# Other tile lengths, and the helper changes that go with them, in a hybrid decoder layer

**Trace summary.** One profiled execution on the slowest core, in us unless ns is written; L12 is line 12 of the kernel. 1 busy time (PEld: TensorE's weight loads), 2 busy tenths in 40 slices (PEclk: granted clock), 3 DMA queues, 4 the chain that ended last, 5 costly groups with the idle time before them and its releaser, 6 DMA issues.

```text
span 3014.6 us, 47371 instructions; the slowest of 8 cores (3010.9 to 3014.6 us)
## 1 busy us (share of the span) xinstructions
PE 2978.7 (99%) x17124; PEld 1675.4 (56%) x17124; DVE 2396.4 (79%) x2479; ACT 784.2 (26%) x1027; POOL 317.0 (11%) x604
## 2 busy tenths in 40 slices
PE   8999999999999999999999999999999999999998
PEld 5755567675444444444444444445664445457776
DVE  4579995899999538999987327999998269999343
ACT  3221233412113314112123214112123131124313
POOL 1101011111001000000001000001111000011110
PEclk9999999999999999999999999999999999999999
DMA  9985499989547566547746567456985554649874
GB/s 184 161 181 97 75 169 166 191 144 191 90 67 133 95 143 134 86 68 151 154 77 132 93 122 147 75 84 106 199 141 93 101 113 72 100 73 170 164 117 94
DMA packets 111538, 373.13 MB, mean 124 GB/s; under 512 B 11856, under 2 KB 14032, under 8 KB 111312
## 3 DMA queue, kind: packets, MB, share of 16 engines
q0 software_dynamic: 86400, 277.91, 57.3%
q1 hardware_dynamic: 24768, 92.02, 10.2%
q10 hardware_dynamic: 144, 0.17, 0.0%
HBM read 614.37 MB, written 33.55 MB: 215 GB/s over the span
## 4 chain that ended last, share of the span: by engine, by line
PE 92%; DVE 3%; issue 3%; ACT 1%; DMA 1%; DVEq 0%; ACTq 0%; POOLq 0%
PE ps L1025 91%; DVE acc L1382 1%; PE ps L978 1%; DVE uT L1366 1%; DVE ff L1452 0%; DVE region L1458 0%; DMA wslot<-wpack 0%; DMA hT<-xT 0%; PE ps L988 0%; DVE abuf L1373 0%; DVE region L1442 0%; ACT acc L1203 0%; ACT L1137 0%; ACT rs L1142 0%; ACT rs L1137 0%
## 5 line engine op out<-in xcount | busy, mean ns | idle before, releaser
L1025 PE MATMUL ps<-uT,wslot 128*128 128x480 bf16 (+2 forms) x11168 | 1975.1, 338 | 14.6 <-DVE abuf L1373 6.0
L1025 PEld LDWEIGHTS ps<-uT,wslot 128*128 128x128 bf16 x11168 | 1093.7, 98 | 877.1 <-issue 21.1
L1382 DVE SCALAR_TENSOR_TENSOR acc<-abuf,vecs_sb,acc 128x960 f32<-128x960 f32 (+2 forms) x1200 | 1220.6, 1063 | 17.6 <-ACT acc L1173 4.3
L1025 PE MATMUL ps<-region,wslot 128*128 128x480 bf16 (+2 forms) x4072 | 718.7, 337 | 1.9 <-DVE region L1458 1.9
L1502 POOL DMA_DIRECT2D wslot<-wpack x600 | 316.8, 528 | 2662.3 <-PE ps L1025 2626.3
L1025 PEld LDWEIGHTS ps<-region,wslot 128*128 128x128 bf16 x4072 | 398.2, 98 | 312.2 <-issue 2.6
L1045 ACT ACTIVATE ff<-ps 128x960 f32<-128x960 f32 (+2 forms) x198 | 172.4, 871 | 854.5 <-PE ps L1025 854.4
L1257 DVE TENSOR_TENSOR region<-ff,ps 128x960 bf16<-128x960 f32 (+2 forms) x220 | 219.8, 999 | 86.6 <-PE ps L1025 84.5
L1025 PE MATMUL ps<-acc,wslot 128*128 128x480 bf16 (+2 forms) x1632 | 276.9, 328 | 0.6 <-DVE acc L1481 0.4
L1025 PEld LDWEIGHTS ps<-acc,wslot 128*128 128x128 bf16 x1632 | 159.1, 98 | 111.7 <-issue 2.7
L1336 DVE TENSOR_TENSOR rs<-rs,fs 128x960 f32<-128x960 f32 (+2 forms) x122 | 125.2, 1026 | 35.8 <-ACT fs L1114 35.8
(11 more groups left out here) (89 smaller groups left out, 929.5 us busy)
## 6 DMA issues: line engine op xcount, KB each, us to landing
wslot<-wpack POOLq DMA_DIRECT2D x400, 512.0 KB, 6.2
wslot<-wpack POOLq DMA_DIRECT2D x160, 352.0 KB, 4.3
region<-xT SPq DMA_DIRECT2D x32, 480.0 KB, 9.4
hT<-xT SPq DMA_DIRECT2D x12, 960.0 KB, 21.3
h<-hT SPq DMA_DIRECT2D x12, 960.0 KB, 8.7
hT<-h SPq DMA_DIRECT2D x12, 960.0 KB, 6.7
outT<-hT SPq DMA_DIRECT2D x12, 960.0 KB, 14.4
wslot<-wpack POOLq DMA_DIRECT2D x40, 256.0 KB, 6.1
```

Of the source, the lines that this page charges most:

```text
L1025: last = pe.matmul(ps[:, h * BANK:h * BANK + n], lhsT=lhs, rhs=rhs[:, h * n:(h + 1) * n], start=(k == 0), stop=(k == nk - 1))
L1382: dve.scalar_tensor_tensor(out=a, in0=ab_at(m, j, k, TL[m]), scalar=vcol(V_ADW + j * CA + k), in1=a, op0=ALU.mult, op1=ALU.add).then_inc(m ...
```

**Old kernel.**

| | before |
|---|---|
| time, median of 3 runs | 3015.85 us (3014.83 to 3017.79) |
| the profiled execution's own time; its span | 3016.14 us; 3014.6 us |
| TensorE (PE) busy, matmuls | 2978.7 us, 17,124 |
| VectorE (DVE) busy | 2396.4 us |
| ScalarE (ACT) busy | 784.2 us |
| taps (DVE, L1382) | 1200 operations, 1220.6 us |
| weight loads' DMA queue (q0) | 277.91 MB, 57.3% of 16 engines' span |
| a 512 KB weight load, issue to landing | median 6.2 us over the span; longest between 35 and 160 us: 19.2 us |
| PE waiting for one weight load | 4.5 us, once (the first) |
| granted TensorE clock, mean of the core | 0.996 to 0.998 |

**Reference program.**

```
D_MODEL, BATCH, SEQ, D_FF, CONV_A, CONV_B = 1024, 8, 4096, 2816, 31, 3
def swiglu(x, w_gate, w_up, w_down):
    return (silu(x @ w_gate) * (x @ w_up)) @ w_down

h = h + 0.5 * swiglu(rmsnorm(h, ffn1_norm), ffn1_w_gate, ffn1_w_up, ffn1_w_down)
u = rmsnorm(h, mix_norm)
a_val, a_gate, b_B, b_C, b_x, g_a, g_b = split(u @ w_in)      # seven times 1024 columns
a = causal_depthwise_conv(a_val * sigmoid(a_gate), a_dw_w) + a_dw_b    # 31 taps
y_a = silu(layernorm(a, a_ln_g, a_ln_b)) @ a_w_out
y_b = (b_B * causal_depthwise_conv(b_C * b_x, b_conv_w)) @ b_w_out     # 3 taps
h = h + (sigmoid(g_a) * y_a + sigmoid(g_b) * y_b) @ w_o
h = h + 0.5 * swiglu(rmsnorm(h, ffn2_norm), ffn2_w_gate, ffn2_w_up, ffn2_w_down)
return rmsnorm(h, final_norm)
```

**Change tried.** The tiles become 512, 1024, 1024, 1024 and 512. A tile of 512 is one PSUM bank, and has one matmul per weight block in place of two. Six weight slots take the place of eight, and two slots for the mixers' gates that of three. Alongside: two of the four pieces of the first tile's input are loaded from ScalarE's queue; the first norm adds fewer squares on VectorE and more on TensorE; the bf16 part of a sum is read as the upper half of its float32 words, so that the ScalarE copy falls away; the last tile's final part is cut into 272 and 240; the scheduler's priorities and estimates differ; the idle matmuls ahead of the first product come in other groups. Hunks that only follow from these are left out.

```diff
@@ -13,7 +13,7 @@
 D = 1024
 KC = 8
 SEQ = 4096
-TL = [576, 960, 960, 960, 640]
+TL = [512, 1024, 1024, 1024, 512]
 NT = len(TL)
 TOFF = [sum(TL[:t]) for t in range(NT + 1)]
 TMAX = max(TL)
...
@@ -38,10 +38,10 @@
 V_BCW = V_ADW + 8 * CA
 NV = V_BCW + 8 * CB
 
-NW = 8
+NW = 6
 NFF = 2
 NFS = 4
-NTH = 3
+NTH = 2
 NCX = 2
 NAB = 3
 
...
@@ -68,13 +68,17 @@
 PRE = (0, LQ)
 
 DIRECT = {("W", _t): 1 for _t in range(NT)}
-DIRECT.update({("x", 0): 2, ("W", LT - 1): 2, ("W", LT): 2, ("Y", LT): 2})
+DIRECT.update({("x", 0): 4, ("W", LT - 1): 2, ("W", LT): 2, ("Y", LT): 2})
 
 LN_OWN = {LT: 2}
 
+SQ_PRIO = {(n, _t): 1 for n in "xMY" for _t in range(NT) if (n, _t) != ("x", 0)}
+
 DVE_SQ = (4, 5, 6, 7)
 
 HALVED = (4, 5, 6, 7)
+PART = (272, 240)
+PART_AT = (0, 272)
 
 
 
...
@@ -158,6 +162,8 @@
 
     LAT = {"pe": 0.28, "act": 0.25, "dve": 0.2, "sp": 8.0}
     LOAD = 1.28
+
+    EARLY = {("W", 1): 0.0, ("W", 2): 0.0, ("W", 3): 1.2}
     TABLE = {"silu": "sigmoid", "aact": "sigmoid", "tha": "sigmoid", "thb": "sigmoid", "thc": "sigmoid",
              "ln": "log", "ex": "log", "yln": "log", "yex": "log", "yld": "log", "wld": "log"}
 
...
@@ -265,6 +271,8 @@
                 s = max(now, r)
                 if pool is self.stats and self.unscaled and s <= now + 0.7:
                     return s, pool, i
+                if pool is self.stats and s <= now + self.EARLY.get(pool[i][0][1:], -1.0):
+                    return s, pool, i
                 if pool is self.side and s <= now + 0.01 and self.side_due(pool[i][0]):
                     return s, pool, i
                 if pool is self.main and best is not None and best[1] is self.side and s <= best[0] + 0.3:
...
@@ -451,13 +464,12 @@
             on_dve = square(n, t, k)[0] == "sv"
             o.add("dve" if on_dve else "act", square(n, t, k), dve_us(t) if on_dve else act_us(t),
                   [src(k)] + list(behind) + (rs_freed_by((n, t)) if k == 0 else []),
-                  ring="fs" if k and (n, t) != ("x", 0) else None,
+                  SQ_PRIO.get((n, t), 0), ring="fs" if k and (n, t) != ("x", 0) else None,
                   until=("st", n, t) if direct(n, t, k) else ("sum", n, t, k))
         ns = KC - DIRECT.get((n, t), 0)
         for k in range(1, ns):
             o.add("dve", ("sum", n, t, k), dve_us(t), [square(n, t, k), ("sq", n, t, 0) if k == 1 else ("sum", n, t, k - 1)], prio)
-        o.add("act", ("hi", n, t), act_us(t), [("sum", n, t, ns - 1)], ring="fs", until=("st", n, t))
-        o.add("dve", ("lo", n, t), dve_us(t), [("hi", n, t)], prio)
+        o.add("dve", ("lo", n, t), dve_us(t), [("sum", n, t, ns - 1)], prio, ring="fs", until=("st", n, t))
         o.add("pe", ("st", n, t), pe_ns(2 * (2 + KC - ns), t), [("lo", n, t)] + [square(n, t, k) for k in range(ns, KC)])
         o.stats.append([("st", n, t)])
         o.add("act", ("ln", n, t), act_us(t), [("st", n, t)])
...
@@ -526,25 +539,25 @@
                 o.add("dve", ("sum", "Y", t, k), dve_us(t), [("sq", "Y", t, k), ("sq", "Y", t, 0) if k == 1 else ("sum", "Y", t, k - 1)], 2)
         o.add("act", ("yld", 0), 1.5, [("silu", q, FC - 1)])
         for h in range(2):
+            share = PART[h] / t_all
             for d in HALVED:
-                o.add("pe", ("dh", d, h), pe_ns(11, t))
+                o.add("pe", ("dh", d, h), pe_ns(22, t) * share)
                 o.main.append([("dh", d, h)])
-                o.add("dve", ("rh", d, h), dve_us(t) / 2, [("dh", d, h)])
+                o.add("dve", ("rh", d, h), dve_us(t) * share, [("dh", d, h)])
                 own = direct("Y", t, d)
-                o.add("act", ("yq", d, h), act_us(t) / 2, [("rh", d, h), ("yld", 0)], ring="fs",
+                o.add("act", ("yq", d, h), act_us(t) * share, [("rh", d, h), ("yld", 0)], ring="fs",
                       until=("yst", h) if own else ("ys", d, h))
                 if not own:
-                    o.add("dve", ("ys", d, h), dve_us(t) / 2, [("yq", d, h), ("sum", "Y", t, d - 1) if d == first else ("ys", d - 1, h)], 1)
-            o.add("act", ("yhi", h), act_us(t) / 2, [("ys", KC - 1 - DIRECT["Y", t], h)], ring="fs", until=("yst", h))
-            o.add("dve", ("ylo", h), dve_us(t) / 2, [("yhi", h)], 1)
-            o.add("pe", ("yst", h), pe_ns(2 + DIRECT["Y", t], t), [("ylo", h)] + [("yq", d, h) for d in HALVED if direct("Y", t, d)])
+                    o.add("dve", ("ys", d, h), dve_us(t) * share, [("yq", d, h), ("sum", "Y", t, d - 1) if d == first else ("ys", d - 1, h)], 1)
+            o.add("dve", ("ylo", h), dve_us(t) * share, [("ys", KC - 1 - DIRECT["Y", t], h)], 1, ring="fs", until=("yst", h))
+            o.add("pe", ("yst", h), 2 * pe_ns(2 + DIRECT["Y", t], t) * share, [("ylo", h)] + [("yq", d, h) for d in HALVED if direct("Y", t, d)])
             o.stats.append([("yst", h)])
-            o.add("act", ("yln", h), act_us(t) / 2, [("yst", h)])
-            o.add("act", ("yex", h), act_us(t) / 2, [("yln", h)])
+            o.add("act", ("yln", h), act_us(t) * share, [("yst", h)])
+            o.add("act", ("yex", h), act_us(t) * share, [("yln", h)])
             for k in range(KC):
-                o.add("act", ("yg", k, h), act_us(t) / 2, [("yq", k, h) if k in HALVED else ("sq", "Y", t, k)], 1)
+                o.add("act", ("yg", k, h), act_us(t) * share, [("yq", k, h) if k in HALVED else ("sq", "Y", t, k)], 1)
             for c in range(4):
-                o.add("dve", ("yf", c, h), dve_us(t), [("yex", h), ("yg", 2 * c, h), ("yg", 2 * c + 1, h)], 3)
+                o.add("dve", ("yf", c, h), 2 * dve_us(t) * share, [("yex", h), ("yg", 2 * c, h), ("yg", 2 * c + 1, h)], 3)
                 o.add("sp", ("yo", c, h), 3.3, [("yf", c, h)])
 
     def x_norm(t, q):
...
@@ -864,11 +876,12 @@
             return psum[group[ev] % 4]
 
         def ps3(ev):
-            n = TL[tile_of(ev)] // 2
-            return in_slot(ev)[:].rearrange("p (h n) -> p h n", h=2)[:, :, 0:n]
+            b = banks(tile_of(ev))
+            return in_slot(ev)[:, 0:b * BANK].rearrange("p (h n) -> p h n", h=b)[:, :, 0:TL[tile_of(ev)] // b]
 
         def two(ap):
-            return ap.rearrange("p (h n) -> p h n", h=2)
+
+            return ap.rearrange("p (h n) -> p h n", h=1 if ap.shape[-1] <= BANK else 2)
 
         def a_f(f, t):
             return region[:, (f % FH) * TL[t]:(f % FH + 1) * TL[t]]
...
@@ -924,8 +937,15 @@
             return uT[0][:, k, 0:n] if q == 0 else acc_lo(k, UNITS[q][0])[:, 0:n]
 
         def half(ap, h):
-            n = TL[LT] // 2
-            return ap[:, h * n:(h + 1) * n]
+            return ap[:, PART_AT[h]:PART_AT[h] + PART[h]]
+
+        def upper(ap):
+
+            return ap.bitcast(BF16).rearrange("p (n two) -> p n two", two=2)[:, :, 1]
+
+        def summed(n, t):
+
+            return (ls[0] if n == "L0" else ls[1] if n == "L1" else rs[RS_OF[n, t]])[:, 0:TL[t]]
 
         def pair(d, t, c):
             a = KC * TOFF[t] + 2 * c * TL[t]
...
@@ -944,19 +964,20 @@
 
             pe.wait_ge(s_init, 1)
             warm(8)
-            pe.wait_ge(*done("pu", 0, 0))
-            warm(6)
+            for k in range(0, KC, 2):
+                pe.wait_ge(*done("pu", 0, k))
+                warm(6)
             for ev in pe_seq:
                 kind, t = ev[0], tile_of(ev)
-                n, ps, g = TL[t] // 2, in_slot(ev), group[ev]
+                n, ps, g = TL[t] // banks(t), in_slot(ev), group[ev]
                 if g >= 4 and takes_slot(ev):
                     pe.wait_ge(*done(*psum_freed_by(freed_last(slot_seq[g - 4]))))
                 if kind == "yst":
                     h = ev[1]
+                    n = PART[h]
                     pe.wait_ge(*done("ylo", h))
-                    pe.wait_ge(*done("yhi", h))
-                    pe.matmul(ps[:, 0:n], lhsT=ones[:], rhs=fs_hi(("yhi", h), n), start=True, stop=False)
-                    pe.matmul(ps[:, 0:n], lhsT=ones[:], rhs=fs_lo(("yhi", h), n), start=False, stop=False)
+                    pe.matmul(ps[:, 0:n], lhsT=ones[:], rhs=upper(half(rs[RS_OF["Y", t]], h)), start=True, stop=False)
+                    pe.matmul(ps[:, 0:n], lhsT=ones[:], rhs=fs_hi(("ylo", h), n), start=False, stop=False)
                     for k in range(KC - DIRECT["Y", t], KC):
                         pe.wait_ge(*done("yq", k, h))
                         last = pe.matmul(ps[:, 0:n], lhsT=ones[:], rhs=fs_hi(("yq", k, h), n), start=False, stop=(k == KC - 1))
...
@@ -964,8 +985,7 @@
                     continue
                 if kind == "st":
                     pe.wait_ge(*done("lo", *ev[1:]))
-                    pe.wait_ge(*done("hi", *ev[1:]))
-                    parts = [fs_hi(("hi",) + ev[1:], TL[t]), fs_lo(("hi",) + ev[1:], TL[t])]
+                    parts = [upper(summed(*ev[1:])), fs_hi(("lo",) + ev[1:], TL[t])]
                     for k in range(KC - DIRECT.get(ev[1:], 0), KC):
                         pe.wait_ge(*done(*square(*ev[1:], k)))
                         parts.append(square_at(ev[1], t, k))
...
```

(73 more changed lines are left out.)

**After the run.** Slower: a run takes 1.0% more time than it did.

The changed kernel takes 3046.64 us (median of 4 runs, 3045.94 to 3051.08) against 3016.05 us: a ratio of 1.0103, interval [1.0091, 1.0115]. It is 30.6 us slower.

What follows compares the result with a forecast made beforehand. TensorE bound (busy 2978.7 of 3014.6 us). Gains of about 12 us (8.4 matmuls, 2 to 3 end, 1 to 2 start) against 5 us of waits and 1 us for VectorE and gate slot gave 3009 us, range 2999 to 3027.

Steps and rivals of the forecast that it cites:

- The matmuls: TensorE: same columns in about 3,370 fewer matmuls, each costing some 2.5 ns beyond its columns, gives back 8.4 us.
- The ends: Before the first and behind the last matmuls: 1 to 2 us gained at the start, 2 to 3 at the end.
- the lead swallows most of each excess; I put down 5 us of new waits in all: Small tiles' weight stream: five slabs ahead, some 17 us, hide most excess transfer time; 5 us of new waits remain.
- The sentence for the other side: Small tiles: transfers fall behind in all four stages, each losing 6 to 8 us, ending near 3030 us; slower had 0.29.
- the term: The forecast's 5 us of new waits, from the weight stream's 3.3 us per 512 KB slab against 3.45 us of matmuls.
- The rival: six slots for eight: Lead theory of the experiments: six weight slots hand out a load too late, and eight would hide it; no chance given.
- VectorE and the gate slots: Large tiles' taps, 19 us more on VectorE from 64 more columns, and the lost gate slot: left at 1 us.

**Why the prediction was wrong.**

**The main cause.** The kernel became 30.6 us slower (3046.6 against 3016.05 us) because in a tile of 512 positions the weight loads and the other transfers together take about as long as the matmuls, or longer. Every tile passes over all weights once, and in the last tile's mixers they cost 6.24 us of all 16 DMA engines per MB, with the new tiles as with the old. In that stage the engines worked 121 us on transfers, 100 of them on weights, and the matmuls come to 112; the stage took 124 us. Before, at 640 positions, they worked 130 us in the same stage, and it took 143 us, nearly all of it matmuls. Two runs show that it is the bytes: with half of each weight load left out the changed kernel took 3004.8 us, and with one eighth left out 3019.5 us, with all else as it was. With half the bytes TensorE lost 21 us between its first and its last matmul, where the changed kernel lost 67 and the kernel before 26.

**The matmuls: right.** The forecast was 8.4 us from some 3,370 fewer matmuls at 2.5 ns each above their columns. Measured: 215.8 ns at 512 columns, and 2954 us for all of them where it had been 2962. The Trainium skill, "TensorE: Matmul & The Clock Gate", section "Back-to-back issue gap", gives N/2.4 + 2.5 ns as the gap of an isolated matmul; the trace agrees for a sustained stream with its weight loads (259.00 us for 1,200). The same section has 131 ns as the sustained spacing at 512 columns; here it is 215.8, and the measurement decides.

**The ends: at the start the size came out, by luck; at the end it was too much.** 1 to 2 us were forecast at the start and 2 to 3 at the end. The first product starts at 21.1 us instead of 18.2: ScalarE's first work now waits for a small vector load that takes 10.03 us in between the input's pieces, and idle matmuls follow until 21.1 us. But from there on TensorE has its full clock of 2.4 GHz; before, its first product ran at 1.2 GHz. The granted clock is the third number from the end, first before, then after:

```profile
18.00:24.00 6.00, 5.81 (x25) 3.73 (x26) 3.03 (x4) 0.68 (x1) 0.54 (x2) 0.50 1.09 182
...
21.00:35.00 14.00, 14.00 (x66) 6.30 (x65) 8.50 (x14) 4.40 (x6) 1.59 (x3) 1.00 1.03 162
```

From its first product to 35 us TensorE lost 5.5 us before and nothing now, so that by then the changed kernel was some 2.5 us ahead: about the size that was forecast, but mostly by the clock, which the forecast had not named. (It stands as a smaller loss in the 41 us below.) Behind the last matmul the profiled core took 7.1 us instead of 8.0. With the tiles and slots put back and all other edits kept, the kernel took 3013.2 us: 2 us gained at most (ratio 0.9982 to 1.0003), not 4.

**The wrong step: "the lead swallows most of each excess; I put down 5 us of new waits in all".** The shortage itself had been read from the stages, and rather high: 135 us of transfer in 122 us of the last tile's FFN1, and 125 in 107 of its mixers. The engines then worked 126 us in an FFN1 of 134, and 121 in mixers of 124. But the five slabs ahead did not swallow it. They are 17 us between the issue of a load and its use, and the landing comes out of these: 6 us where the engines had room, but up to 18.4 us in that FFN1 and 20.2 in those mixers, where the previous tile's output was stored and, in FFN1, the tile's input loaded at the same time. Before, seven slabs were 27 to 30 us. It was not that short stages followed each other: FFN1 of the two small tiles lost 7.6 and 12.0 us, though the stage behind each had room (DMA share 0.66 and 0.53). TensorE's loss between its first and its last matmul rose from 26 to 67 us. That is 41 us where 5 stood in the sum: 41 lost, 8.4 gained, about 2 lost by the later first product and the shorter end together, is 34.6 us in the profiled execution (span 3049.2 against 3014.6). The sentence for the other side had the right cause, counted four stages at 6 to 8 us and stopped at 3030 us; all six stages of the small tiles lost, 3.6 to 12.1 us each (before, 0 to 4.2).

**What the term had left out.** It was worked out for the weight loads alone. TensorE's waits for these were 22.8 us in 20 waits. A second part came through the other transfers: the residual's pieces took a median of 15.8 us to load back in the last mixers instead of 8.0 (16.5 in the first), so the norm and the first product of the FFN2 that followed were late (waits of 5.6 us at the end of the first mixers and 5.9 at the end of the last, put down to VectorE and ScalarE). The Trainium skill, "DMA: Bandwidth & Descriptors", section "Issuing engines are not separate DMA queues", says that transfers issued by different engines run on the same 16 DMA engines and interleave; the trace agrees, as the pieces issued by SyncE slowed down beside GpSimd's weight stream. The third part was the clock, up to 7 us, which the forecast did not have at all (below).

**The rival: six slots for eight.** It is real, and small where it was tried. With tiles of 576 to 960, six weight slots and two gate slots took 3016.7 us against 3013.2 with eight and three. With a last tile of 512, six took 3050.1 us and eight 3045.3; with eight all waits for weights were gone in that tile, and it still lost 20 us where six lost 26 and half the weight bytes 6. Of these 20 us, 3.9 and 4.5 were waits behind loads of the input and of the residual, and up to 5 the lower clock. The changed tiles themselves were not run with eight slots.

**VectorE and the gate slots: right to leave out for this change.** With half the weight bytes TensorE was busy all 121 us of the last tile's FFN1 beside a VectorE that was also busy all 121. The lost gate slot was not run by itself; with the old tiles it and the two weight slots together took 3.5 us. For VectorE it is no rule: with a first tile of 704 TensorE waited 14.3 us in one piece for the layer norm behind the convolution of that tile.

What stays open: whether the limit of the weight stream lies in the DMA engines or in the memory that eight cores read at the same time; no run parted the two.

**What to carry to other kernels.**

Where each tile streams all weights, find the engine time per MB of that stream from its queue's share, and compare it, with the other traffic of the same stage added, with the stage's matmuls: the shortest tile decides, not the mean (57% of the span here). A stage at a DMA share of 0.9 has about a tenth to give; here the cut of a tile by a fifth, from 640 to 512, took all of it. Weigh the lead against the landing time in the busiest stretch, and not the median: 17 us stood against 18 to 20. More slots took away the waits for weights here, and 6 of 26 us; the loads of input and residual stayed as late.

**What was not expected of the hardware.**

Short waits cost clock too. Stretches of the changed kernel, columns as above (the granted clock is the third number from the end):

```profile
515.00:540.00 25.00, 18.45 (x78) 7.71 (x76) 13.44 (x19) 10.72 (x14) 1.05 (x2) 0.86 1.02 225
...
2276.00:2306.00 30.00, 27.69 (x121) 12.05 (x120) 28.98 (x34) 6.87 (x11) 5.28 (x10) 0.94 0.82 141
2520.00:2550.00 30.00, 25.21 (x104) 10.37 (x102) 19.07 (x19) 13.31 (x20) 2.33 (x5) 0.89 0.50 76
2815.00:2850.00 35.00, 26.56 (x114) 11.16 (x114) 17.49 (x23) 8.51 (x20) 4.74 (x9) 0.95 1.05 211
2905.00:2935.00 30.00, 24.15 (x100) 10.09 (x98) 14.11 (x22) 13.66 (x21) 3.18 (x6) 0.89 0.88 162
```

Part of each stretch ran at 1.2 in place of 2.4 GHz, in or after waits that left TensorE idle 2.3 to 8.4 us of it. A mean of 0.86 over 25 us is 3.5 us of full clock; the five come to 13.7 us. Before, there were 3 us behind the first product (mean 0.50 from 18 to 24 us) and 3.3 us in one such stretch (2460 to 2490 us, mean 0.89). So up to 7 of the 41 us are the clock's, the part of it that fell on matmuls.

The price of the weight stream did not move: 6.24 us per MB written in the last mixers, with a DMA share of 0.91 as with 0.98, while the time to landing rose from 8.3 to 13.2 us. It is the price of loads of this size: with half of each left out a MB cost 0.523 x 115 / 8.65 = 6.95 us. With two more slots the landing rose again, from 15.5 to 19.9 us, at a share of 0.98 and 0.96, and TensorE waited less: the time to landing told how many loads stood in the queue, and the share whether there was room.
